# The inverse roots of the final RMSNorm on GpSimd instead of ScalarE and VectorE

## The diff under test

Six GpSimd instructions for each pair of tiles make the inverse roots: the row sum plus D times epsilon, its power of -0.5 (tensor_tensor with ALU.pow against a column that holds -0.5), and one refinement step of four instructions. Each instruction waits for the one ahead by a semaphore. ScalarE no longer takes the two square roots, nor the dummy square root ahead of them, and VectorE no longer refines: it waits for the semaphore `last_root` and norms.

```diff
@@ block.scalar
-        act.activation(v(stat, 42, [1, 1]), v(stat, 48, [1, 1]), ACT.Sqrt)
         for n in range(NT):
             act.wait_ge(sem("x2"), NT + n + 1)
             act.activation(v(xjunk, D * n, [1, D]), v(xf, D * n, [1, D]), ACT.Square,
                            accum_out=v(stat, n, [1, 1])).then_inc(sem("squares"), 1)
-            if n % 2:
-                roots(NT + 4 + n // 2, n - 1, 2)
@@ block.vector
         for n in range(NT):
             last_sum(n)
         for n in range(NT):
-            if n % 2 == 0:
-                inverse_root(NT + 4 + n // 2, n, 2)
+            dve.wait_ge(sem("last_root"), 8 + 6 * (n // 2))
             last_norm(n)
@@ block.gpsimd, at its end
+        made = [2]
+        pool.memset(v(stat, 50, [1, 1]), -0.5).then_inc(sem("last_root"), 1)
+        pool.wait_ge(sem("last_root"), 2)
+
+        def next_root(ins):
+            ins.then_inc(sem("last_root"), 1)
+            made[0] += 1
+            pool.wait_ge(sem("last_root"), made[0])
+
+        def last_inverse(k, j):
+
+            total, guess, step, inverse = (v(stat, o + j, [1, 2]) for o in (0, 8, 16, 24))
+            pool.wait_ge(sem("squares"), sums_of(k))
+            next_root(pool.tensor_scalar(total, total, D * EPS, None, ADD))
+            next_root(pool.tensor_tensor(guess, total, v(stat, 50, [0, 2]), ALU.pow))
+            next_root(pool.tensor_tensor(step, guess, guess, MUL))
+            next_root(pool.tensor_tensor(step, total, step, MUL))
+            next_root(pool.tensor_scalar(step, step, -0.5 * math.sqrt(D), 1.5 * math.sqrt(D), MUL, ADD))
+            next_root(pool.tensor_tensor(inverse, step, guess, MUL))
+
+        last_inverse(NT + 4, 0)
+        last_inverse(NT + 5, 2)
```

## The program it belongs to

```python
def rms_norm(x, g):
    x32 = x.astype(jnp.float32)
    y = x32 * lax.rsqrt(jnp.mean(x32 * x32, axis=-1, keepdims=True) + RMS_EPS)
    return (y * g.astype(jnp.float32)).astype(x.dtype)

def reference(x, mem, ...):
    for l in range(DEPTH):                       # DEPTH = 1
        h = rms_norm(x, norm_mix[l])
        ...                                      # three gated branches
        x = x + merged @ w_out[l]
        h2 = rms_norm(x, norm_ffn[l])
        x = x + hierarchical_moe(h2, ...)        # 16 experts, two for each token
    return rms_norm(x, final_norm)
```

## The kernel as it stood

| | |
|---|---|
| time, median of 3 | 624.11 us (622.76 to 624.18) |
| span of the profiled execution | 620.5 us |
| PE busy | 592.2 us (95%) |
| DVE busy | 421.4 us (68%) |
| ACT busy | 324.6 us (52%) |
| POOL busy | 212.4 us (34%) |
| granted TensorE clock, mean | 0.990 |

### Its profile

The page is one execution under the profiler, slowest core; times in us unless marked ns, Lnnn a source line. Parts: engine busy times, 40 slices in busy tenths (PEclk is TensorE's granted clock), DMA queues, the critical chain, the costliest instruction groups (busy, mean ns, idle before and its releaser), DMA issues.

```text
span 620.5 us, 9153 instructions
## 1 busy us (share of the span) xinstructions
PE 592.2 (95%) x3210; PEld 474.2 (76%) x3210; DVE 421.4 (68%) x790; ACT 324.6 (52%) x539; POOL 212.4 (34%) x234
## 2 busy tenths in 40 slices
PE   6999999999999999999999999999799999999992
PEld 4888788879777767777777888887477788888871
DVE  4898314992487573554842379438789899999967
ACT  5864342231354434454253327234468899899863
POOL 3609987993000900000000000022643974751210
PEclk8999999999999999999999999999999999999997
DMA  9997424210452222122322335974599999999745
GB/s 305 158 243 189 111 69 137 80 57 1 122 151 68 69 77 77 53 69 68 102 69 68 100 91 138 306 287 168 161 350 410 383 379 384 391 380 384 253 108 179
DMA packets 89377, 111.62 MB, mean 180 GB/s; under 512 B 19629, under 2 KB 66895, under 8 KB 89336
## 3 DMA queue, kind: packets, MB, share of 16 engines
q1 hardware_dynamic: 79088, 93.61, 46.5%
q0 software_dynamic: 7280, 15.25, 9.4%
q10 hardware_dynamic: 2968, 2.22, 1.3%
HBM read 102.08 MB, written 14.75 MB: 188 GB/s over the span
## 4 chain that ended last, share of the span: by engine, by line
PE 78%; DVE 8%; DMA 4%; SPq 4%; ACT 3%; issue 2%; DVEq 0%; ACTq 0%
PE bank L1654 21%; PE bank L1656 21%; PE bank L1655 20%; DMA raw<-in_w_mem_kv 3%; PE bank L1836 2%; PE bank L1810 2%; PE bank L1823 2%; PE bank L2046 2%; DVE e_lo L1538 2%; PE bank L1771 1%; SPq L461 1%; DMA xf<-acc_scratch 1%; PE bank L1775 1%; PE bank L1956 1%; ACT e_hi L818 1%
## 5 line engine op out<-in xcount | busy, mean ns | idle before, releaser
L1016 DVE TENSOR_TENSOR w_lo<-raw,w_hi 128x1024 fp32r<-128x1024 f32 x55 | 74.0, 1346 | 105.0 <-ACT w_hi L567 104.5
L1654 PE MATMUL bank<-h_hi,w_hi 128*128 128x512 f32 x320 | 128.2, 401 | 0.2 <-DVE w_lo L1016 0.2
L1656 PE MATMUL bank<-h_hi,w_lo 128*128 128x512 f32 x320 | 124.9, 390 | 0.0
L1655 PE MATMUL bank<-h_lo,w_hi 128*128 128x512 f32 x320 | 124.6, 389 | 0.0
L1538 DVE TENSOR_TENSOR e_lo<-eraw,e_hi 128x2048 fp32r<-128x2048 f32 x47 | 106.9, 2301 | 5.4 <-ACT e_hi L818 5.2
L818 ACT CAST e_hi<-eraw 128x2048 fp32r<-128x2048 f32 x48 | 92.0, 1918 | 7.4 <-PE bank L1656 7.4
L567 ACT CAST w_hi<-raw 128x1024 fp32r<-128x1024 f32 x55 | 57.5, 1046 | 33.9 <-PE bank L1656 33.6
L1656 PEld LDWEIGHTS bank<-h_hi,w_lo 128*128 128x128 f32 x320 | 60.0, 188 | 13.0
L1654 PEld LDWEIGHTS bank<-h_hi,w_hi 128*128 128x128 f32 x320 | 60.2, 188 | 12.4 <-issue 0.7
L1655 PEld LDWEIGHTS bank<-h_lo,w_hi 128*128 128x128 f32 x320 | 60.2, 188 | 11.4
L2288 POOL TENSOR_TENSOR wcf<-wcf,prt 128x160 f32<-128x160 f32 x1 | 0.5, 457 | 195.5 <-DMA wcf<-in_moe_w_fine 195.5
(11 more groups left out here) (407 smaller groups left out, 1238.8 us busy)
## 6 DMA issues: line engine op xcount, KB each, us to landing
raw<-in_w_in SPq DMA_DIRECT2D x40, 512.0 KB, 3.8
eraw<-in_moe_w_gate SPq DMA_DIRECT2D x32, 512.0 KB, 12.0
eraw<-in_moe_w_up SPq DMA_DIRECT2D x32, 512.0 KB, 17.3
eraw<-in_moe_w_down SPq DMA_DIRECT2D x32, 512.0 KB, 12.9
raw<-in_w_out SPq DMA_DIRECT2D x8, 512.0 KB, 3.8
x_sb<-in_x SPq DMA_DIRECT2D x4, 512.0 KB, 5.2
raw<-in_w_mem_kv SPq DMA_DIRECT2D x4, 512.0 KB, 15.8
raw<-in_w_br_na SPq DMA_DIRECT2D x4, 512.0 KB, 3.4
```

The lines of the kernel that those rows point to most:

```text
L1016: dve.tensor_tensor(v(l_, o, [1, 1024]), v(raw, 1024 * (c % RAW), [1, 1024]), raw32(v(h_, o, [1, 1024])), SUB).then_inc(sem("w_lo_done"), 1)
L1654: pe.matmul(dst, w[0], x[0], start=first, stop=False)
L1655: pe.matmul(dst, w[0], x[1], start=False, stop=False)
L1656: return pe.matmul(dst, w[1], x[0], start=False, stop=last)
```

## Expected

TensorE bounds the kernel overall, but VectorE sets the end; the second GpSimd chain ending at 614.3 instead of 614.80 takes off 0.5 us, giving 623.6 us, between 622.4 and 625.4, most likely within the noise.

## On the chip

Change in run time: +0.24%.

The changed kernel is slower: 625.49 us median of 12 runs (624.44 to 627.32) against 623.89 us for the kernel before, also 12 runs. The ratio is 1.0024, with a 95% interval of 1.0014 to 1.0034, so about 1.5 us more.

What follows compares the result with a forecast made beforehand.

Steps and rivals of the forecast that it cites:

- a gain of 0.5 us: At the kernel's end: the second GpSimd chain ends at 614.3 instead of VectorE's 614.80, taking 0.5 us off the end.
- VectorE's order of sums, roots and norms: At the end, TensorE finished: VectorE's last sum ends at 610.78, first norms run 611.55 to 614.03, next starts at 614.80.
- the two refinements on VectorE: Two gaps between VectorE's last sums and norms, 0.77 us each, 1.54 together: the most the change can give back, 0.25%.
- a GpSimd chain takes about 2.25 us: Six instructions per tile pair: five plain ones at 0.25 us, 1.25 together, plus 1.0 for the power; about 2.3 with handover.
- The first norms were forecast 0.15 us sooner: VectorE's norms after the first GpSimd chain: start at 611.4 instead of 611.55 and end at 613.9.
- the second chain: GpSimd's roots releasing VectorE's next norm: can start at about 611.97, 2.8 us before that norm, and ends at 614.3.
- the end follows VectorE's path plus the stores: Kernel end: the 0.5 us by which the second chain beats VectorE's 614.80 comes off the end in full.
- a long power is the strongest way to a slower kernel: GpSimd's power at 3.5 us or more: chains last 4.8 us, the second ends at 616.8, time about 626.1 us.
- the ScalarE roots and their table load were hidden: ScalarE's removed square roots were hidden, and their table load ran in idle time ahead of the squares: no gain.

## Afterwards

### Why the prediction was wrong

The main cause: the change gives GpSimd work in the last microseconds, and the program cannot close until about 6.9 us after GpSimd's last instruction. The record of this closing is the drain, a row on each engine at the program's last line. In the changed kernel GpSimd's drain ran from 617.1 to 624.0 us, 1.5 us past the landing of the last store (622.5), and the span ended at 624.2. A single memset of 0.10 us put on GpSimd behind VectorE's last norm in the otherwise unchanged kernel cost 4.3 us (ratio 1.0069, interval 1.0052 to 1.0086). The second cause: VectorE's own norms held GpSimd up, and the second of its two chains of six instructions, on which the norms of tiles 2 and 3 wait, took 3.7 us instead of the 2.2 of the first. Together, against the mean of two traces of the kernel before: the norm of tile 2, the third, starts 0.55 us later, counted from the first of TensorE's last 32 matmuls, and the drain adds 1.5 us behind the stores, 2.0 in all. Timed, the kernel lost 1.6 us (625.49 against 623.89). The rest, about 0.45 us, lies outside the spans: the device time is 2.03 to 2.20 us longer than the span in the kernel before and 1.56 to 1.78 us longer in the others, which is not explained.

The prediction was 623.6 us, a gain of 0.5 us, in a range up to 625.4. Step by step:

- That TensorE has finished and VectorE's order of sums, roots and norms sets the third norm in the kernel before: right, with the waits of the sums for the tiles from DRAM on top (0.22 us in one trace, 0.74 in another). That the two refinements on VectorE, 1.54 us together, are the most that can be had: right as a bound for VectorE's path.
- That a GpSimd chain takes about 2.25 us: right where VectorE did not disturb it, in part by luck. It measured 2.17 us in the first chain, the power 0.74 us where 1.0 was estimated, and the plain instructions 0.19 to 0.23 us with 0.07 to 0.11 between them. From one start to the next the five plain ones took 1.40 us together where 1.25 was estimated, and the power 0.81; the two errors nearly cancel. The first norms were forecast 0.15 us sooner and came 0.13 us sooner (9.94 against 10.07 us after the first of the last matmuls).
- That the second chain, which starts beside the norms of tiles 0 and 1, takes as long as the first: wrong. It took 3.69 us. Its tensor_scalar and power measured 0.91 and 1.60 us beside VectorE's norms, whose two tensor operands, the tile and the gains, both lie in SBUF. With a PSUM operand in place of the gains, which leaves the gains out of these two tiles, the norms were as long as before, the two instructions measured 0.23 and 0.71 us, and the third norm started 12.85 us after the first of the last matmuls instead of 14.13. Against 13.32 in the trace of the kernel before from which the forecast was made that is the gain of 0.5 us that had been forecast, and the last square ends at the same point in both (10.53 and 10.49 us after the first of those matmuls). The Trainium skill states the rule, in the page "SBUF — State Buffer", section "Who interferes with whom": a VectorE instruction with two SBUF inputs contends with a GpSimd instruction that reads SBUF, the one that comes later waits, and a VectorE instruction with at most one SBUF input, outside the 2-port perf modes, does not contend. The trace agrees with that rule, with 0.91 and 1.60 us against 0.23 and 0.71.
- The warning stood in the trace before, in the very row that priced the plain instructions: GpSimd's copy of 128x1 at 471.55 us, 0.19 us. The same line runs 16 times. Three take 0.19 to 0.21 us. Nine take 0.72 to 0.79 us; each of these starts before an indirect DMA instruction of GpSimd itself has ended, and ends 0.2 us behind it. Four take 1.89 to 2.17 us; each of these starts beside VectorE's subtraction of two tensors in SBUF (at 493.18 us, for 2.29 us, in the case shown) and ends within 0.05 us of it.

```profile
493.34 2.17 POOL L2355 COPY wcur<-idx 128x1 f32<-128x1 f32 x1
...
505.14 0.19 POOL L2355 COPY wcur<-idx 128x1 f32<-128x1 f32 x1
```

- It stood also farther from the change, where GpSimd makes products of 128x128. Of the same multiply one took 0.42 us with VectorE idle, and one took 1.43 us beside VectorE's subtraction of two tensors in SBUF (71.40 to 72.93 us). The timeline, first GpSimd's rows and then VectorE's:

```profile
71.03 0.42 POOL L371 TENSOR_TENSOR pjunk<-phase 128x128 f32<-128x128 f32 x1
...
71.80 1.43 POOL L373 TENSOR_TENSOR pjunk<-phase 128x128 f32<-128x128 f32 x1
```

```profile
71.40 1.53 DVE L1016 TENSOR_TENSOR w_lo<-raw,w_hi 128x1024 fp32r<-128x1024 f32 x1 [5.62 <-ACT w_hi L567]
```

- That the end follows VectorE's path plus the stores, with nothing in the sum for the closing of GpSimd's queue: wrong, and this is the step that turned a small gain into a loss. In the kernel before GpSimd's last instruction ended 25 us before the end; its drain, begun at 593.7, was over by 602.0 and did not count. Even where VectorE did not disturb GpSimd (the kernel with the PSUM operand) the drain closed about 1.5 us after the last store's landing, and the end in its trace, 20.1 us after the first of the last matmuls, was later than in both traces of the kernel before (19.0 and 19.6). Its timed ratio was 0.9992 (0.9973 to 1.0011), from 1.7 us faster to 0.7 us slower, too wide to size this.
- The drain and the last norms both start from the end of the second chain. So even an undisturbed chain does not win, by an estimate from the traces: in the kernel before the last square ends at 611.97 us, so a chain of 2.2 us would end at 614.2. In the changed kernel the span ended 7.3 us behind the second chain's end (616.92 to 624.2). That makes 621.5 against the 620.5 of the kernel before; to be level, the chain would have to be over by 613.2, 1.2 us after the last square.
- That a long power is the strongest way to a slower kernel: wrong. Its price did not add up either: a power of 3.5 us was to make each chain 4.8 us long and the second end at 616.8 us. But GpSimd runs one chain behind the other; the first would end at 613.9 and the second at 618.7, which puts the third norm 3.9 us later and not 2.0. The power costs 0.55 us more than a multiply. With a multiply in its place the kernel was still slower than before, 1.0021 (1.0007 to 1.0035), and the delay moved to the tensor_scalar ahead of it, 1.12 us instead of 0.23.
- That the ScalarE roots and their table load were hidden: right; the squares run without a table load after the change, and the roots were off the path.

With GpSimd making only the first pair's roots, so that its drain ends before the stores land and no norm runs beside its chain, the loss was gone: 0.9987 (0.9974 to 0.9999). How much of that lies below 1 by chance is open: its trace has the third norm at 13.20 us, only 0.1 us sooner than the first trace of the kernel before and 0.6 sooner than the second. Its median device time is 0.6 us lower (623.07 against 623.66), but its median span only 0.2 us (621.4 against 621.6): most of the difference lies outside the span.

### What to carry to other kernels

Before you move late work to an engine that has been idle at the end, look at the drain that closes its queue: here GpSimd's last instruction had to end about 7 us before the end of the program, and whatever comes later is paid in full. Price a short GpSimd instruction by its duration beside the VectorE instructions that it will meet, not by its shortest one: a copy of 0.19 us that elsewhere in the same trace takes 2.17 us is held up by something. And a chain of waits that ends with an engine's last counted instruction does not show the drains; the rows of the program's last line do.

### What the runs showed of the hardware

- GpSimd's drain at the end of the program lasted 6.86 us in all five traces that ended on its arithmetic, and 6.99 us behind a memset. In the kernel before its record is 8.32 us long, from 593.7, but begins ahead of GpSimd's last instruction, a copy from 594.33 to 595.10, and ends 6.9 us behind it. TensorE's took 4.27, VectorE's 2.65 and ScalarE's 0.33 or 1.18. Why GpSimd's is so long was not tried.
- GpSimd's power on 128x2 takes 0.71 to 0.74 us and its multiply 0.19 to 0.20 us when VectorE does not hold them up; beside VectorE's norms with two SBUF operands the power took 1.60 us in both traces.
- The last 32 matmuls started anywhere between 601.25 and 603.27 us over eight traces, 601.25 and 602.83 for one and the same kernel: a single pair of spans does not size a change of 2 us.
